# Second transform of the prompt slab moved into the gated half, blocks of P taken from both ends, and a new spread of the first transform's items

### What is the reference?

```python
DEPTH, D_MODEL, CHUNK = 2, 1024, 128     # x_prompt (8, 2048, 1024), x_sample (1, 16384, 1024), the same weights
def mixer_ab(h, w_in, sgu_gain, w_s, b_s, w_out):
    p = h @ w_in
    u, v, f = gelu(p[..., :512]), gelu(p[..., 512:1024]), p[..., 1024:]
    v = rmsnorm(v.reshape(Bn, S, 4, 128), sgu_gain)
    s = einsum('hpq,bnqhd->bnphd', w_s, chunks_of_128(v)) + b_s
    a = u * s
    ff = fftn(f.reshape(Bn, S, 4, 128), axes=(1, 3), norm='ortho').real    # over sequence and group
    return concat([a, ff], -1) @ w_out
def mixer_c(...):   # gate_b * dwconv3(gate_c * z), then @ w_out
def conv_ffn(h, w_up, conv_w, conv_b, w_down):      # D_FF = 2816
    hu = dwconv3(h @ w_up, conv_w, conv_b)
    return (silu(hu[..., :D_FF]) * hu[..., D_FF:]) @ w_down
def trunk(x, ...):
    for l in range(2):
        x = x + (mixer_ab if l == 0 else mixer_c)(rmsnorm(x), ...)
        x = x + conv_ffn(rmsnorm(x), ...)
    return rmsnorm(x)
```

### Which lines change?

- Phase `u2p` is gone. Its 65 frequencies and the four `wf` products run inside gated half 1 of p: 8 or 9 frequencies after each of the 8 units. POp buffers move from XNB to SQ, the second ZBp buffer from SCRF to the staging buffer.
- In all gated halves the spatial product runs two units behind instead of one, with three VN and three UU buffers.
- P lies in DRAM with the partition first, so one partition's rows of a block of P are contiguous. Blocks are taken alternately from the two ends (frequencies j and 128-j are stored together), and the first two are loaded before `u3` begins, as soon as their own rows have been stored.
- The table of the second transform of s (`TB_s`) is loaded as 10 tiles of 7 frequencies with 2016 bytes per partition, instead of 65 loads of 288 bytes per partition, into XNB. The first frequency of s comes 4 units later.
- The norm of half 1 of p moves from the start phase into gated half 0; its three x loads are issued at items 11 to 13 instead of 3 to 5. Loads of x for s are issued earlier, one by one.
- The 128 items are spread by phase: 16, 22 and 18 in three of the up phases, instead of about 20 in each.

```diff
@@ phase_list
-        out.append(Phase("ab", slab, "ab", 0, ab_tiles(), ("fin", "p", 1, (0, 2, 4), 1) if slab == "s" else None))
+        out.append(Phase("ab", slab, "ab", 0, ab_tiles(), ("fin", "p", 1, (0, 2, 4), 1) if slab == "s" else ("ab", "p", 1, (0, 2, 4), 1)))
         if slab == "p":
-            out.append(Phase("u2p", "p", "ab", 0))
             out.append(Phase("ab", "p", "ab", 1, ab_tiles()))
@@ buffers
-    ZBp = [t.bitcast(BF16)... for t in (XTB[:, :], SCRF[:, 0:2048])]
+    ZBp = [t.bitcast(BF16)... for t in (XTB[:, :], WSR[:, 0:2048])]
-    UU = [SCRF[:, 1024 + i * 512:1536 + i * 512] for i in range(2)]
+    UU = [SCRF[:, 1024 + i * 512:1536 + i * 512] for i in range(2)] + [WBF[0][:, 2048:3072].bitcast(F32)]
-    VN = [XNB[:, i * 512:(i + 1) * 512] for i in range(2)]
+    VN = [XNB[:, i * 512:(i + 1) * 512] for i in range(3)]
+    TBs = [XNB[:, i * 1024:i * 1024 + 1008] for i in range(2)]
@@ background items
-    U1S = [(0, 414, 128)]
+    U1S = [(0, 24, 5), (24, 48, 7), (48, 114, 16), (114, 138, 8), (138, 204, 22), (204, 228, 10), (228, 252, 9),
+           (252, 276, 3), (276, 300, 11), (300, 324, 6), (324, 390, 18), (390, 414, 13)]
-        slot[414 + 1 + (j * 88) // 65] = ("p", j)
+        slot[414 + 5 + (j * 84) // 65] = ("p", j)
+    def block(slab, u):
+        n = -(-128 // RB[slab])
+        i = u // 2 if u % 2 == 0 else n - 1 - u // 2
+        r0, r1 = i * RB[slab], min(128, (i + 1) * RB[slab])
+        return r0, r1, max(min(r, 128 - r) for r in range(r0, r1))
+    def freqs(u):
+        return range(65 * u // 8, 65 * (u + 1) // 8)
@@ SyncE: tables, stores and loads of P
-            eng.dma_start(out=TBB[:, (j % 2) * 144:(j % 2) * 144 + 144], in_=TB_d["s"][j])...
+            if j % 7 == 0 and j < 63:
+                m = j // 7 + 1
+                if j:
+                    q.wait_ge(pe_done, ("u2s", j - 1))
+                eng.dma_start(out=TBs[m % 2], in_=TB_d["s"][m]).then_inc(*tb_in[m % 2].tick(m))
-                eng.dma_start(out=Pd[slab][j:129 - j:128 - 2 * j].rearrange("r p k -> p r k"),
+                eng.dma_start(out=Pd[slab][:, j:129 - j:128 - 2 * j, :],
+        def load_p(slab, u):
+            r0, r1, jm = block(slab, u)
+            n = 8 if slab == "p" else 3
+            for i in range(n):
+                q.wait_ge(p_out[i], (slab, jm - (jm - i) % n))
+            w = 16 * K1[slab]
+            eng.dma_start(out=PBLK[slab][u % 2][:, 0:(r1 - r0) * w]..., in_=Pd[slab][:, r0:r1, :])...
@@ SyncE: start and gated halves
-                    if i < 6:
-                        x_tile("p", i // 3, i % 3)
+                    if i < 3:
+                        x_tile("p", 0, i)
+                    if i in (11, 12, 13):
+                        x_tile("p", 1, i - 11)
+                if ph.slab == "s" and ph.half == 0:
+                    q.wait_ge(pe_done, ("end", pi - 1))
+                    load_p("s", 0)
+                    load_p("s", 1)
+                elif pi == 2:
+                    q.wait_ge(pe_done, ("end", pi - 1))
+                    load_zp(1)
+                    for j in range(65 + 3):
+                        if j < 65 and j % 4 == 0 and j >= 4 and j // 4 + 1 < 17:
+                            load_zp(j // 4 + 1)
+                        ...
+                        if 0 <= j - 3 < 65:
+                            store_p("p", j - 3)
+                        if j == 40:
+                            q.wait_ge(pe_done, ("wf", 3, 3))
+                            load_p("p", 0)
+                            load_p("p", 1)
@@ TensorE, gated half
-                    if u:
-                        spatial(u - 1)
+                    if u >= 2:
+                        spatial(u - 2)
                     norm_do(pi, u)
+                    if pi == 2:
+                        if u < 4:
+                            wf_do(u)
+                        for j in freqs(u):
+                            u2p(j)
+                spatial(2 * ng - 2)
                 spatial(2 * ng - 1)
```

More of the change, by code:

```diff
@@ L262, in build_once @@
     stage_in = [sem("stage_in%d" % i, 16) for i in range(2)]
+    tb_in = [sem("tb_in%d" % i, 16) for i in range(2)]
     w_in = [sem("w_in%d" % i, 16) for i in range(4)]
@@ L467, in x_tile @@
                 a = 0 if half == 0 else 2179
+                if half == 1:
+                    q.wait_ge(act_done, ("sq", x3, 3))
+                    q.wait_ge(dve_done, ("ap", x3, 3))
                 eng.dma_start(out=XH, in_=xT["s"][:, :, a:a + 125]).then_inc(*x_in[i].tick((slab, i)))
@@ L475, in x_tile @@
                 a, b = split3(lo, hi)[t]
-                for s_ in range(3 * half, 3 * half + 3):
+                for s_ in range(3 * half, 3 * half + t + 1):
                     q.wait_ge(y_out[s_], ("p", s_))
@@ L488, in y_tile @@
                 *y_out[half * 3 + t].tick((slab, half * 3 + t)))
+        x3 = [i for i, ph in enumerate(phases) if ph.norm and ph.norm[:3] == ("ab", "s", 0)][0]
         g = 0
@@ L521, in prog_sp @@
                             *stage_in[g_ % 2].tick(8 + g_))
[L522 to L534, removed]
+                elif pi == 2:
+                    for g_ in range(4):
+                        q.wait_ge(pool_done, ("piece", 8 + g_))
+                    q.wait_ge(pe_done, ("end", pi - 1))
[3 more added lines that the diff above has]
+                            load_zp(j // 4 + 1)
+                        if j in (12, 20, 28, 36):
+                            g_ = (12, 20, 28, 36).index(j)
+                            q.wait_ge(act_done, ("wf", g_))
+                            eng.dma_start(out=wd["wf"][g_], in_=WFO[g_ % 2]).then_inc(*wf_out[g_].tick(g_))
+                        if 0 <= j - 3 < 65:
[4 more added lines that the diff above has]
+                            load_p("p", 1)
+                    weights(ph.w0 + 2)
+                else:
+                    weights(ph.w0 + 2)
+                    for u in range(2 * ng):
+                        t = norm_at(ph, u, 4)
+                        if t is not None:
+                            y_tile(pi, t)
+                            if t:
+                                x_tile("s", 1, t - 1)
+                    if ph.half == 0:
+                        x_tile("s", 1, 2)
             elif ph.kind == "u3":
@@ L537, in prog_sp @@
                 weights(ph.w0)
[L538 to L556, removed]
+                for u in range(2, units(ph)):
+                    q.wait_ge(pe_done, ("u3", slab, u - 2))
+                    load_p(slab, u)
+                    if slab == "s" and u == 3:
                         x_tile("s", 1, 3)
-                    if slab == "p" and u == 4:
+                    if slab == "p" and u == 6:
                         for i in range(4):
@@ L575, in prog_sp @@
                             y_tile(pi, t)
+                    if ph.kind == "up" and ph.slab == "p" and ph.stage == "f1" and ph.half == 1 and u in (24, 36, 48):
+                        x_tile("s", 0, u // 12 - 2)
                     if ph.norm and ph.norm[0] == "ab" and ph.slab == "p":
                         if u == 0:
-                            for t in range(3):
-                                x_tile("s", 0, t)
                             x_tile("s", 0, 3)
@@ L675, in bg_tail, with wf_evac @@
                 item_square(prep[g])
+        def wf_evac(g_):
+            if g_ >= 2:
+                q.wait_ge(wf_out[g_ - 2], g_ - 2)
+            for c2 in range(4):
+                b, n = plan.get(("bank", "wf", g_, c2), (0, 0))
+                q.wait_ge(pe_done, ("wf", g_, c2))
+                for c in range(2):
+                    ct = c2 * 2 + c
+                    eng.activation(out=WFO[g_ % 2][:, ct * 256:(ct + 1) * 256],
+                                   in_=PS[:, b * 512 + c * 256:b * 512 + (c + 1) * 256], func=AF.Copy,
+                                   scale=gvec[:, ct:ct + 1]).then_inc(*act_done.tick(("free", b, n)))
+            act_done.name(("wf", g_))
         q.wait_ge(pool_done, "init")
@@ L685, in prog_act @@
                         item_square(i + 1)
[L686 to L689, removed]
+                    if i in (5, 8, 11):
+                        start_square(q, eng, (i - 5) // 3)
+                    if i in (6, 9, 12):
+                        start_root(q, eng, (i - 6) // 3)
             elif kind == "ab":
@@ L720, in prog_act @@
                     norm_tail(pi, u)
[L721 to L748, removed]
-                             in_=bank(b).rearrange("p (c s k) -> p c s k", c=8, s=2)).then_inc(
-                        *act_done.tick(("free", b, n)))
-                    act_done.name(("po", "p", j))
+                    if pi == 2:
+                        if u < 4:
+                            wf_evac(u)
+                        for j in freqs(u):
+                            if j % 2 == 0:
+                                u2_evac(q, eng, eng.copy, act_done, j)
             elif kind == "u3":
@@ L864, in start_root, with u2_evac @@
```

(58 more changed lines are left out.)

127 lines of the change are left out of this document (46 added, 81 removed).

### Where does the old version spend its time?

One profiled execution on the slowest core, in us unless ns is written; L12 is line 12 of the kernel. 1 busy time (PEld: TensorE's weight loads), 2 busy tenths in 40 slices (PEclk: granted clock), 3 DMA queues, 4 the chain that ended last, 5 costly groups with the idle time before them and its releaser, 6 DMA issues.

```text
span 3344.6 us, 64886 instructions; the slowest of 8 cores (3312.7 to 3344.6 us)
## 1 busy us (share of the span) xinstructions
PE 2953.1 (88%) x21664; PEld 1999.0 (60%) x21664; DVE 1911.0 (57%) x3733; ACT 1604.2 (48%) x2772; POOL 1068.9 (32%) x1383
## 2 busy tenths in 40 slices
PE   2558889899999989896898688999999999999995
PEld 0448555566665556564666586666666666666663
DVE  3423367558646567635662444884782667864952
ACT  3333467648635457735562442562561324654631
POOL 4402468646444248741220202230230000321320
PEclk9759999999999999998999898999999999999997
DMA  8374789955585569977887551222222122222423
GB/s 254 115 198 127 221 265 281 304 169 166 174 264 193 169 198 292 282 216 173 221 249 219 118 161 40 81 79 74 76 84 76 52 92 67 76 82 70 107 83 60
DMA packets 246183, 520.78 MB, mean 156 GB/s; under 512 B 32208, under 2 KB 122576, under 8 KB 245856
## 3 DMA queue, kind: packets, MB, share of 16 engines
q1 hardware_dynamic: 245856, 516.63, 51.8%
HBM read 394.92 MB, written 121.63 MB: 154 GB/s over the span
## 4 chain that ended last, share of the span: by engine, by line
PE 63%; DMA 17%; POOL 5%; issue 5%; DVE 4%; ACT 3%; SPq 2%; POOLq 0%; DVEq 0%; ACTq 0%
PE PS L1450 25%; PE PS L1427 22%; PE PS L1474 8%; DMA WST<-up_w 7%; PE PS L1395 4%; PE PS L1242 2%; DMA TBB<-TB_s 2%; POOL WBF L1114 2%; DMA Z_p<-ZOB 1%; DMA XTB<-xtok_s 1%; DMA P_s<-ZOB 1%; DMA WST<-dn_w 1%; DVE SCRF L1079 1%; PE PS L1258 1%; DVE XR L925 1%
## 5 line engine op out<-in xcount | busy, mean ns | idle before, releaser
L1450 PE MATMUL PS<-HR,WBF 128*128 128x344 bf16 (+3 forms) x8448 | 1274.6, 311 | 38.5 <-DVE SCRF L1050 38.3
L1050 DVE SCALAR_TENSOR_TENSOR SCRF<-PS,fcw_t,SCRF 128x342 f32<-128x342 f32 (+3 forms) x2112 | 1076.1, 568 | 341.2 <-ACT SCRF L798 338.2
L1450 PEld LDWEIGHTS PS<-HR,WBF 128*128 128x128 bf16 x8448 | 818.2, 98 | 480.0 <-issue 58.2
L1427 PE MATMUL PS<-BR,WBF 128*128 128x342 bf16 (+3 forms) x5568 | 838.0, 311 | 16.8 <-POOL BR L1212 8.8
L798 ACT ACTIVATE SCRF<-PS,fcb_t,fcw_t 128x342 f32<-128x342 f32 (+3 forms) x1056 | 614.2, 634 | 468.0 <-PE PS L1450 371.5
L1212 POOL TENSOR_TENSOR BR<-SCRF 128x341 bf16<-128x341 f32 (+2 forms) x528 | 438.5, 836 | 1244.0 <-ACT SCRF L783 1209.2
L1427 PEld LDWEIGHTS PS<-BR,WBF 128*128 128x128 bf16 x5568 | 545.7, 98 | 296.8 <-issue 20.2
L1025 DVE TENSOR_TENSOR XR<-PS,XR 128x342 f32<-128x342 f32 (+3 forms) x384 | 190.9, 511 | 580.5 <-PE PS L1427 580.5
L1474 PE MATMUL PS<-HR,WBF 128*128 128x343 bf16 (+4 forms) x2304 | 341.7, 308 | 6.8 <-DVE BR L1085 6.7
L1474 PEld LDWEIGHTS PS<-HR,WBF 128*128 128x128 bf16 x2304 | 222.5, 97 | 125.0 <-issue 11.7
L645 ACT ACTIVATE XNB<-XTB 128x1024 bf16<-128x1024 f32 x144 | 152.2, 1057 | 287.6 <-PE PS L1258 156.7
(11 more groups left out here) (79 smaller groups left out, 1893.6 us busy)
## 6 DMA issues: line engine op xcount, KB each, us to landing
WBF<-wd_up SPq DMA_DIRECT2D x132, 512.0 KB, 3.5
XTB<-xtok_s SPq DMA_DIRECT2D x128, 512.0 KB, 5.7
WST<-up_w SPq DMA_DIRECT2D x88, 512.0 KB, 6.7
WBF<-wd_dn SPq DMA_DIRECT2D x48, 704.0 KB, 4.3
Z_s<-ZOB SPq DMA_DIRECT2D x128, 256.0 KB, 5.6
XTB<-Z_s SPq DMA_DIRECT2D x63, 512.0 KB, 4.1
wd_up<-WBF SPq DMA_DIRECT2D x44, 512.0 KB, 7.8
WST<-dn_w SPq DMA_DIRECT2D x32, 704.0 KB, 8.1
```

The costliest lines, as they stand in the source:

```text
L1050: eng.scalar_tensor_tensor(out=dst[:, 0:n_], in0=PS[:, b * 512 + tap:b * 512 + tap + n_], scalar=fw[:, tap, j:j + 1], in1=dst[:, 0:n_], op ...
L1427: m = eng.matmul(bank(b, t1 - t0), lhsT=wb[:, c * 128:(c + 1) * 128], rhs=src[:, c, t0 - o0:t1 - o0], start=(c == 0), stop=(c == nk - 1))
L1450: m = eng.matmul(bank(b, hn), lhsT=wb[:, hf * 1024 + c * 128:hf * 1024 + (c + 1) * 128], rhs=H[:, c, t0 - 1 - hb:t1 + 1 - hb], start=(c == ...
```

### How fast was the old version?

| what | value |
|---|---|
| time, median of 3 runs (range) | 3348.3 us (3346.75 to 3651.82) |
| profiled execution: its own time, its span | 3346.47 us, 3344.6 us (core 6) |
| TensorE busy | 2953.1 us, 88% of the span |
| VectorE, ScalarE, GpSimd busy | 57%, 48%, 32% |
| DMA, share of 16 engines | 51.8% (queue q1) |
| chain that ended last | PE 63%, DMA 17%, POOL 5%, issue 5% |
| TensorE busy tenths, slices of 83.6 us | 2558889899999989896898688999999999999995 |
| DMA busy tenths, same slices | 8374789955585569977887551222222122222423 |

### What was expected?

TensorE was taken to set the end over most of the span, often waiting or at half clock. Terms 32+10+25+22+17+6 = 112 us, of which 98 were taken off for new waits, gave 3250 us; range 3210 to 3292 us.

### Faster or slower?

Change in run time: -0.48%.

The changed kernel takes 3338.85 us, the kernel before 3354.43 us in the same rounds (medians of 11 runs each): a ratio of 0.9952, 95% interval 0.9938 to 0.9966. It is faster, by about 0.5% or 16 us, where the prediction had taken 98 us off. The two medians take in slow runs, in which the cores of one die show a lower granted clock; the ratio is of the fast runs, whose medians are 3334.3 and 3348.3 us. The profiled run of the changed kernel took 3336.48 us.

What follows compares the result with a forecast made beforehand.

Steps and rivals of the forecast that it cites:

- Merging the second transform of p with gated half 1: Second transform and gated half of p: transfers stay, matmuls run beneath them, 112 us becomes about 80, 32 us off.
- What had been feared most: Merged phase of p: bursts of 8 frequencies wait for Z and block the half at half clock; time about 3355 us.
- The opening: DMA-bound start: half 1's three x loads of 1.4 MB leave it, 16 us there, of which 10 us counted.
- Two units of slack for the spatial product: Spatial products waited 61.0 us for VectorE; two units of slack take about 25 us beyond what the merge covers.
- The frequencies of s: Waits of 35.0 us for the table's load and 17.1 us for an evacuation; later start and wide tables take 22 us.
- Early blocks of P: Blocks of P for s cost 16.2 us; early loads take 12 us there and some 5 us in p.
- The spread of the items: First up phase, 180 us for 160.08 us of matmuls at 0.91 DMA: 4 items fewer are 3 MB, 6 us counted.

### Why was the prediction wrong?

The direction was right and the size was not: 98 us were taken off, 16 us came. The main cause is that waits of TensorE were added up as time to be saved, while behind most of them another step ended at almost the same time. TensorE's waits for VectorE in the spatial product fell from 61.0 to 35.6 us, and gated half 1 of s, which has no norm and no frequencies, took 52.2 us before and 52.4 us after. The wait of 35.0 us for the table of s is gone, and the one for ScalarE rose from 17.1 to 40.1 us. To this come two costs that the prediction had put at nothing: a norm that was moved into a busy phase took 15 us, and the place of the table's request in the queue 12 to 18 us.

**Merging the second transform of p with gated half 1: 32 us predicted, 17 us measured.** With all 65 frequencies put behind the half's last unit the two gated halves of p took 192.4 us against 175.7 us. The mechanism (transfers beneath the matmuls) was right and the size was off. The sum had taken 71 us of full DMA as what sets the time. The transfers came to about that (0.67 of 88 us and 0.68 of the 12 us behind it, 67 us by this count), but the merged half took 88 us where 80 was forecast: TensorE was busy 69.4 us of them, stood idle 5.8 us for the moved norm and 11.7 us ahead of matmuls of the frequencies. What had been feared most, bursts of frequencies that wait for Z at half clock, came only in small part. The clock was 0.81, and of the 11.7 us of idle time 6.2 us were for Z and its table (core 0, 182 to 270 us):

```profile
L1305 PE MATMUL PS<-TBB,WSR 32*128 32x64 bf16 x256 | 11.8, 199 | 11.7 <-DMA TBB<-TB_p 6.2 <-DVE SCRF L1028 3.9 <-ACT BR L723 1.4
```

In the kernel before, TensorE had waited 41.5 us for them (core 6):

```profile
PE PS L1378 <- DMA TBB<-TB_p: 41.5, 12, 14.6
```

Behind the merged half TensorE stood still for 11 us, waiting for the `wf` weights. SyncE's issues there and the wait:

```profile
271.44 0.41 SPq L467 DMA_DIRECT2D P_p<-ZOB  x1
271.95 2.64 SPq L400 DMA_DIRECT2D WBF<-wd_wf  x4
```

```profile
PE PS L1429 <- DMA WBF<-wd_wf: 11.4, 1, 11.4
```

All four tiles are requested after the last store of P, in the order of the program, though the kernel's own rule for a buffer (its last reader four tiles back is done) frees two of them at the middle of the half. That an earlier request would save the 11 us was not tried.

**The opening: 10 us off predicted, 10 us lost.** The start, from which the norm of half 1 of p and its loads were taken, did end 5 us sooner. But the norm costs 15 us in the gated halves, in the first of which it now stands. With it put back the two halves took 160.7 us where they took 175 to 177, and `u3` of p began 10 us sooner. The reason is in the chain of waits of gated half 0 in the changed kernel, 130 to 182 us, by line:

```profile
by line: DVE BR L966 27.7%; issue 18.6%; POOL vstat L1191 11.7%; DVE XNB L1013 11.1%; DVE SCRF L1028 7.7%; PE PS L1386 6.6%; PE PS L1268 4.7%; ACT SQ L645 4.6%; DVE vstat L1002 3.7%; POOL HR L1211 2.6%; POOL vstat L1187 2.3%; ACT SCRF L761 
```

L966 is the norm's apply, 5.0 to 5.7 us on VectorE for each of three tiles, in a phase whose pace VectorE and GpSimd already set. The step that failed took the start's DMA share for the whole price and gave VectorE's work no price in its new place.

**Two units of slack for the spatial product: 25 us predicted, none measured.** Gated half 1 of s, which has no norm and no frequencies, took 52.2 us before and 52.4 us after. Gated half 0 of p, once the moved norm was put back to the start, took 57.9 us to its last spatial product with two units of slack, against 58.3 us before with one, and TensorE waited 22.8 us for VectorE in it against 21.9 us. TensorE's waits for VectorE had been read as too little slack. In the trace of half 1 of s they are the sign of a ring of VectorE and GpSimd, in which each step waits for the one ahead of it: scaling, add of the bias, product, root, one full unit in 4.80 us before and 4.81 us after. Letting TensorE run further ahead doesn't shorten a ring that it isn't part of. That the slack gave nothing is measured; that this ring is the reason is read from the traces, since no run made it shorter. With VectorE's sum of squares moved one unit ahead, which was meant to do that, the half took 58.2 us.

**The frequencies of s: 22 us off predicted, 9 us lost.** The up phase went from 231.1 to 246.6 us and its projection from 101.1 to 94.6 us. The step failed in two ways. First, the new table costs more than the old one, though its tiles land no later (252 KB in 3.9 us from issue, against 4.8 us for 36 KB): each wide tile's request waits, in a queue that issues in order, for the frequency that TensorE has yet to do, and the stores of P behind it are held up. With the request moved behind one more frequency the two phases took 328 us, where a kernel on the same chip that keeps the wait took 346 us: this wait alone is worth 18 us there, 12 us against another kernel of that chip that keeps it (340 us) and 13 us against the profile of the changed kernel (341 us). Neither the layout of P nor the moved x loads explain the loss. With the rows of P put first again the phases got no shorter, and with the x loads of s put back behind the frequencies the up phase fell to 242.2 us but the projection rose to 112.6 us. The Trainium skill, page "DMA: Bandwidth & Descriptors", section "Anatomy of one DMA — SWDGE (gpsimd) path", says, in its account of a DMA issued by GpSimd, that any semaphore wait happens on the issuing sequencer before dispatch. Here SyncE issues, and the gap from 1634.6 to 1642.96 us in its issues, up to the end of the frequency that it waits for, agrees.

Second, the waits for the old table weren't time that a better table gives back. With the request moved, the two phases took 328 us where the kernel before took 332 us, though not on the same chip: about 4 us of the 22 came. The longest wait before, and the longest one after:

```profile
1589.22 0.22 PE L1269 MATMUL PS<-TBB,XTB 128*128 128x72 bf16 x1 [14.78 <-DMA TBB<-TB_s]
```

```profile
1560.04 0.22 PE L1318 MATMUL PS<-XNB,XTB 128*128 128x72 bf16 x1 [17.38 <-ACT ZOB L700]
```

Both come while stores of the prompt's result are under way. Before, from 1564 to 1589 us:

```profile
y_p<-XR SPq DMA_DIRECT2D x2, 1360.0 KB, 22.0
```

By the trace the table was only what landed last behind them. The change left these stores as they are, and after it ScalarE waits 17.13 us for a store of P in the same place, and TensorE for ScalarE. No run moved the stores of the result, so that they are the reason is read from the traces.

**Early blocks of P: 17 us predicted, 5 us measured at most.** `u3` of s fell from 81.1 to 76.1 us, `u3` of p not at all: TensorE had waited only 2.8 us for blocks of P there, so the 5 us that were counted for p had no wait behind them. In s the longest wait for a block, 10.2 us, stood before the first matmul of `u3`, and there the `wf` weights took its place with 20.8 us (on the eight cores 7.6 to 12.5 us for the block before, 11.0 to 20.8 us for the weights after). SyncE's issues show why. Before (core 6) the weights go out ahead of the blocks and the x loads:

```profile
1899.26 1.74 SPq L384 DMA_DIRECT2D WBF<-wd_wf  x2
1901.19 10.90 SPq L548 DMA_DIRECT2D BR<-P_s  x2
1912.78 3.08 SPq L478 DMA_DIRECT2D XR<-xT_s  x1
```

After (core 0) the x loads, which the change issues earlier, stand ahead of the last two tiles of weights:

```profile
1898.68 7.96 SPq L513 DMA_DIRECT2D XR<-xT_s  x2
1906.73 1.08 SPq L400 DMA_DIRECT2D WBF<-wd_wf  x2
```

In the median core this wait grew by 9 us. So it covers the 4.4 us by which gated half 0 of s became longer (6.5 to 11.4 us in five variants of the changed kernel that leave this half alone). It was not tried with the weights ahead of the x loads.

**The spread of the items: 6 us predicted, 15 us measured.** With the items evenly spread again the stretch ahead of the frequencies took 1153.9 us against 1138.7 us. Only the first up phase had been priced, at 6 us, and it gave 3.7 us (193.4 to 189.7 us). The larger part came in projection phases, the first ones of which went from 85.9 to 73.2 us with 12 items in 48 units; the down projection ahead of the frequencies paid 8 us back (90.0 to 98.4 us).

What the runs leave open: what sets the pace of the up phase with the frequencies once the table's wait is gone, whether the 512-byte stores of P of p cost anything, and 3.7 us in the rest of s.

### What carries over to other kernels?

When one queue issues everything in order, a transfer that needs a buffer freed by work still ahead belongs behind the request that already waits for that work; wider and rarer transfers can cost more than narrow ones if they stop the queue. A load that is issued earlier also stands ahead of others: look at what the next phase waits for first. Before slack is given to an engine, follow the chain of waits through one unit: if the period between two equal instructions stays the same with a ring of other engines in it, slack only moves the wait. Work moved off one busy stretch has to be priced on every engine of the stretch that receives it, by that engine's own rows.

### What did the runs show of the hardware that had not been expected?

- A GpSimd root over 128x4 elements took 1.01 us, against 1.27 us for its product over 128x512 elements; in a ring of 4.8 us the small step weighs almost as much as the large one.
- While the stores of the prompt's result ran, issuing a transfer, mostly 0.4 us, became slow itself. On the eight cores the third of these stores took 2.7 to 5.9 us to issue, and the load of weights behind it 4.0 to 8.5 us. SyncE of the changed kernel, core 0:

```profile
1544.70 4.10 SPq L522 DMA_DIRECT2D y_p<-XR  x1
1548.85 8.48 SPq L400 DMA_DIRECT2D WBF<-wd_up  x1
```

- Loading a block of P of s (720 KB) in pieces of 5760 bytes and not of 576 took 4.0 to 4.9 us from issue to landing (medians of the eight cores) and not 4.8 to 5.2 us, and moved `u3` of s by 1 us only. The Trainium skill, page "DMA: Bandwidth & Descriptors", section "Specifications", names 512 bytes as the smallest transfer at line rate. Both sizes lie above it, and that pieces ten times as long brought so little agrees; no run here has these blocks in pieces below 512 bytes.
